# Attention: the two output banks of a step, copied by ScalarE and VectorE instead of by ScalarE alone

## What was changed

The copy of the second `po` bank goes from ScalarE to VectorE, with a semaphore count of its own (`o_ev1`). The next step's first output product and the step's result wait for both counts. VectorE's copy stands, in its program order, at the unit at which ScalarE's stands, behind that unit's maximum.

```diff
-        o_ev, o_ready = count("o_ev", 16, 1), count("o_ready", 16)
+        o_ev, o_ev1, o_ready = count("o_ev", 16, 1), count("o_ev1", 16, 1), count("o_ready", 16)
...
                     def evacuate(s):
                         act.wait_ge(pv_mm.sem, pv_mm.past(i, start[s + 1]))
                         act.wait_ge(o_ready.sem, o_ready.past(i, s))
-                        for j in range(2):
-                            g = nc.scalar.activation(oev[:, j, :, :].rearrange("p c d -> p (c d)"), po[j][:, 0:2 * VW], ACT.Copy)
-                        g.then_inc(o_ev.sem, 1)
+                        nc.scalar.activation(oev[:, 0, :, :].rearrange("p c d -> p (c d)"), po[0][:, 0:2 * VW], ACT.Copy)\
+                            .then_inc(o_ev.sem, 1)
...
                         if x == 0:
                             pe.wait_ge(o_ev.sem, o_ev.past(i, s))
+                            pe.wait_ge(o_ev1.sem, o_ev1.past(i, s))
...
+                dve.sem_inc(o_ev1.sem, o_ev1.credit)
...
+                    def evacuate(s):
+
+                        dve.wait_ge(pv_mm.sem, pv_mm.past(i, start[s + 1]))
+                        nc.vector.tensor_copy(oev[:, 1, :, :].rearrange("p c d -> p (c d)"), po[1][:, 0:2 * VW])\
+                            .then_inc(o_ev1.sem, 1)
+
                     def result(s):

                         dve.wait_ge(o_ev.sem, o_ev.past(i, s + 1))
+                        dve.wait_ge(o_ev1.sem, o_ev1.past(i, s + 1))
...
                         if complete_at(k - 2):
                             largest(k - 2)
+                        if k - (PV_LAG - 1) in start[1:NS]:
+                            evacuate(start.index(k - (PV_LAG - 1)) - 1)
                         if k - PV_LAG in start[1:NS]:
                             result(start.index(k - PV_LAG) - 1)
...
                     lower(NQK - 1)
+                    evacuate(NS - 1)
                     result(NS - 1)
```

## What the kernel has to compute

```python
def fox_attention(q, k, v, f_logit, q_gain, k_gain, f_bias):
    qh = rms_norm(heads(q), q_gain).astype(jnp.float32) * (HEAD_DIM ** -0.5)
    kh = rms_norm(heads(k), k_gain).astype(jnp.float32)
    ...
    for i in range(S // Q_BLOCK):
        s = jnp.einsum('bhqd,bhkd->bhqk', qh[:, :, q0:L], kh[:, :, :L])
        s = s + cum[:, :, q0:L, None] - cum[:, :, None, :L]
        causal = jnp.arange(L)[None, :] <= (q0 + jnp.arange(Q_BLOCK))[:, None]
        p = jax.nn.softmax(jnp.where(causal, s, -jnp.inf), axis=-1)
        outs.append(jnp.einsum('bhqk,bhkd->bhqd', p, vh[:, :, :L]))
```

## Baseline

| what | value |
|---|---|
| time, median of 3 runs | 3708.62 us (3708.59 to 3727.57) |
| profiled execution, own time | 3726.19 us |
| its span | 3724.2 us |
| TensorE (PE) busy, of the span | 3462.9 us (93%) |
| VectorE (DVE) busy | 2263.9 us (61%) |
| ScalarE (ACT) busy | 1872.8 us (50%) |
| GpSimd (POOL) busy | 1603.0 us (43%) |
| in the attention, 2150 to 3340 us: PE / DVE / ACT / POOL busy | 1115.76 / 1062.08 / 876.73 / 1020.17 of 1190.00 us |
| TensorE's granted clock in that stretch | 0.99 |

### Profiler output for the unedited kernel

The page is one execution under the profiler, slowest core; times in us unless marked ns, Lnnn a source line. Parts: engine busy times, 40 slices in busy tenths (PEclk is TensorE's granted clock), DMA queues, the critical chain, the costliest instruction groups (busy, mean ns, idle before and its releaser), DMA issues. The chain is left out here.

```text
span 3724.2 us, 79607 instructions
## 1 busy us (share of the span) xinstructions
PE 3462.9 (93%) x26303; PEld 2100.9 (56%) x26303; DVE 2263.9 (61%) x3713; ACT 1872.8 (50%) x3525; POOL 1603.0 (43%) x1999
## 2 busy tenths in 40 slices
PE   6699999999999998699999599999999999979998
PEld 5444444444444444588888366656656656654454
DVE  6443242424334242688784499888988989974544
ACT  2333232323322222577774377777777767763333
POOL 1021120202021120344553288888888888871222
PEclk9999999999999999699997599999999999999999
DMA  7211111111111112223221220120220202214555
GB/s 284 74 55 63 54 63 54 68 61 54 63 54 63 54 66 72 57 79 82 65 57 31 56 56 20 43 57 8 55 44 19 58 9 55 56 61 158 187 180 186
DMA packets 213134, 268.31 MB, mean 72 GB/s; under 512 B 119322, under 2 KB 165058, under 8 KB 206306
## 3 DMA queue, kind: packets, MB, share of 16 engines
q1 hardware_dynamic: 211001, 262.63, 23.2%
q0 software_dynamic: 704, 0.68, 0.1%
q10 hardware_dynamic: 1040, 0.00, 0.0%
HBM read 166.35 MB, written 96.89 MB: 71 GB/s over the span
## 5 line engine op out<-in xcount | busy, mean ns | idle before, releaser
L1993 ACT ACTIVATE p<-psc,xb,sc 128x512 f32<-128x512 f32 (+3 forms) x1152 | 854.7, 742 | 339.3 <-PE psc L2084 325.1
L1971 POOL TENSOR_TENSOR plo<-p 128x512 f16<-128x512 f32 (+2 forms) x864 | 887.3, 1050 | 155.3 <-ACT p L1993 152.5
L2136 DVE TENSOR_REDUCE mx<-pm 128x1 f32<-128x512 f32 (+3 forms) x1200 | 733.3, 636 | 101.6 <-PE pm L2015 90.1
L2063 PE MATMUL po<-v,p 128*128 128x129 f16 x4224 | 520.2, 220 | 35.9 <-ACT oev L1985 33.9
L2065 PE MATMUL po<-v,plo 128*128 128x65 f16 x4224 | 489.0, 192 | 0.0
L2063 PEld LDWEIGHTS po<-v,p 128*128 128x128 bf16 x4224 | 390.0, 97 | 140.4 <-issue 35.5
L689 POOL CAST stage<-qn 128x512 f16<-128x512 f32 x64 | 39.0, 609 | 990.3 <-DVE qn L579 990.3
L2015 PE MATMUL pm<-ka,qa 128*128 128x512 f16 (+3 forms) x1200 | 441.0, 371 | 3.2 <-DVE mx L2136 3.2
L2065 PEld LDWEIGHTS po<-v,plo 128*128 128x128 f16 x4224 | 379.7, 98 | 103.9 <-issue 0.5
L2082 PE MATMUL psc<-qa,ka 128*128 128x512 f16 (+3 forms) x1152 | 420.2, 365 | 0.0
L2084 PE MATMUL psc<-qb,kb 128*128 128x512 f16 (+3 forms) x1152 | 418.9, 364 | 0.0
(11 more groups left out here) (351 smaller groups left out, 5974.2 us busy)
## 6 DMA issues: line engine op xcount, KB each, us to landing
xt<-in_x SPq DMA_DIRECT2D x36, 512.0 KB
scratch_z<-stage SPq DMA_DIRECT2D x72, 256.0 KB, 2.1
y<-scratch_y SPq DMA_DIRECT2D x35, 512.0 KB
g<-scratch_g SPq DMA_DIRECT2D x35, 512.0 KB
xr<-in_x SPq DMA_DIRECT2D x34, 512.0 KB, 6.0
scratch_qk<-stage SPq DMA_DIRECT2D x64, 256.0 KB, 2.6
scratch_g<-stage SPq DMA_DIRECT2D x64, 256.0 KB, 2.0
out<-o SPq DMA_DIRECT2D x32, 512.0 KB, 3.0
```

What stands on the lines that cost most here:

```text
L1971: nc.gpsimd.tensor_tensor(plo[:, k % NP, 0:w], p32[:, k % NP, 0:w], hi[:, 0:w], ALU.subtract)\
L1993: nc.scalar.activation(p32[:, k % NP, 0:w], psc[k % 2][:, 0:w], ACT.Exp, bias=xb[:, u, b, x // 4:x // 4 + 1], scale=m.sc[:, 0:1]).then_inc ...
L2063: nc.tensor.matmul(o[:, oc:oc + VW], hi[:, c0:c0 + P], v[:, u, x, 0:VW], start=(x == 0 and t % 2 == 0), stop=False, skip_group_check=True)
L2136: nc.vector.tensor_reduce(mx[:, s, t, q:q + 1], pm[g][:, 0, 0:w], AX.X, ALU.max).then_inc(pm_d.sem, 1)
```

## Measured

The kernel now needs 0.95% more time.

With the change the kernel takes 3760.74 us (median of 10 runs, 3740.63 to 3778.29) against 3726.16 us before on the same chips (10 runs). The ratio is 1.0095, 95% interval [1.0066, 1.0124]: slower by 35 us, between 25 and 46 us.

What follows compares the result with a forecast made beforehand. The prediction took TensorE to bound the attention, waiting at 64 step ends for output-bank copies. Restarts 0.55 us later at each, 35 us in all, led to a forecast of 3744 us, range 3712 to 3772.

Steps and rivals of the forecast that it cites:

- That VectorE would be behind at the step ends: At attention step ends, VectorE's second-bank copy stands behind a subtraction and a maximum, so it frees the bank later than now.
- both worked examples: At the 2351.46 and 2375 step ends, TensorE would restart at 2353.50 and 2376.34, 1.26 and 0.36 us later than now.
- The copy's length: VectorE's copy of the second output bank at a step end would take 0.42 us, estimated from a 256-wide PSUM reduction.
- The size for a typical step end: At each of 64 attention step ends TensorE would restart 0.55 us later, 35 us in all, within 23 to 81 us.
- the early case: The 2375 step end, where TensorE would restart only 0.36 us later; the low end of 23 to 81 us over 64.
- The catching up: At step ends a stalled TensorE would let VectorE catch up, a reason for taking 0.55 us each from 23 to 81 us total.
- VectorE's added work as a cost of its own: The second-bank copies would add 27 us of work to VectorE over the attention.
- ScalarE's saved time buys nothing: In the attention, time saved on ScalarE by giving up the second copy gains nothing, since ScalarE waits for TensorE anyway.
- The other side: VectorE reaches its copy as the step's last product ends; 17 us gained, about 3692 us; faster by over 0.5% had chance 0.12.

## Looking back

### Why the prediction of a slower kernel was right, and which term was too small

The cause is lateness, and it is shown. The copy of the second bank stands on VectorE behind a subtraction and a maximum, and TensorE may not start the next step before it. TensorE's waits before an output product grew from 35.9 to 83.0 us, and the attention from 1183.4 to 1227.5 us, with TensorE's own work unchanged. With the same copy moved ahead of the maximum the waits were 48.8 us and the attention 1194.8 us; moved ahead of the subtraction too, 19.8 and 1178.5 us. With ScalarE copying both banks and VectorE making, at 60 of the 64 step ends, an equal copy that no output product waits on, they were 42.0 and 1189.1 us, and the time was that of the kernel before (ratio 0.9999, interval 0.9975 to 1.0022).

- **That VectorE would be behind at the step ends: right, and so were both worked examples.** The sum (start of the maximum, the maximum, the copy, the restart) gave restarts 1.26 and 0.36 us later at two step ends. At the same two the wait went from 0.55 to 1.83 us and from 0.55 to 0.92 us, 1.28 and 0.37 us more.
- **The copy's length: right.** 0.42 us was estimated from a reduction of 256 columns; the 64 copies took 412 ns each, 26.4 us in all.
- **The size for a typical step end: too small.** The forecast took 0.55 us, "toward the early case", because narrower maxima stand before some copies and because a stalled TensorE would let VectorE catch up. The waits grew by 47.1 us, and at 60 step ends, not at the 64 that the sum counted, TensorE has such a wait: 0.79 us each, near the middle of the two examples (0.82). In eight step ends in a row they were 0.74, 1.88, 1.16, 1.88, 1.13, 1.83, 0.92 and 1.00 us. The catching up did not come, and there was nothing to catch up: at these two step ends, with the change, VectorE had stood idle for 0.27 and 0.22 us, waiting for a score tile, one instruction before the subtraction. Its delay is made afresh there by the subtraction and the maximum in front of the copy. The forecast total of 35 us agrees with the measured 35 us (25 to 46), but that agreement to the microsecond is luck: the one profiled pair puts the growth of the waits at 47 us and that of the attention at 44 us, in the upper part of that interval.
- **What was left out: the second signal.** The forecast took the restart 0.13 us after the last copy, as with one signal. With two, TensorE restarted 0.24 us after it at 56 of the 60 step ends and 0.19 us at the other four, with the change and also where ScalarE made both copies. That is 6.1 of the 47.1 us, by the run in which ScalarE made both.
- **VectorE's added work as a cost of its own: no sign of it.** The forecast named its 27 us beside the sum. With equal unwaited copies in the same place the attention grew by 5.7 us, and the 6.1 us of longer waits with two signals cover that.
- **ScalarE's saved time buys nothing: right.** Its busy time in the attention fell from 876.60 to 859.66 us while the kernel became slower.
- **The other side, 17 us gained if VectorE came in time: right as a condition, wrong as a price.** With the copy two instructions earlier VectorE was in time and the waits fell by 16.1 us, but the attention by only 4.9 us: TensorE waited 7.7 us longer for the rows that GpSimd prepares from VectorE's maxima (17.2 to 24.9 us), which VectorE then took later.

The Trainium skill (TensorEngine Tiling (Array Packing), PSUM Bottleneck) advises to use both ScalarE and VectorE for moving results out of PSUM where such copies may become the bottleneck. In this kernel the split brought no gain that the runs show, and what it cost hung on its place: the same split measured ratios of 1.0095, 1.0014 and 0.9993 at three places in VectorE's order.

Why some step ends lose 1.3 us and others 0.4 can be read from the subtraction in front of the copy. At the step end with a wait of 1.83 us it ran from 2367.04 to 2368.49, 1.45 us, while a subtraction of GpSimd ran from 2366.91 to 2367.95; it ended 0.54 us after GpSimd's. At the one with 0.92 us it began 0.05 us before GpSimd's and took 0.68 us, while GpSimd's two in a row from there took 2.52 us; two in a row shortly after the first place took 2.03 us. Of the eight waits in a row above, the three of 1.8 us and more have subtractions of 1.37 to 1.51 us in front, the other five of 0.41 to 0.76 us. With the copy ahead of the maximum alone the waits at the same eight step ends still ran from 0.27 to 1.31 us; with it ahead of the subtraction too, from 0.27 to 0.47 us. So the subtraction makes the difference. What makes it long at some of them is a reading. The Trainium skill (SBUF — State Buffer, SBUF: two separate sides) states that a VectorE instruction with two SBUF inputs and a GpSimd instruction that reads SBUF contend for a shared pair of ports, which the one that starts first holds for its whole instruction. The trace agrees at both step ends: the subtraction that began first kept its time (1.04 us of GpSimd, 0.68 us of VectorE), and the other engine's took longer. No run here takes GpSimd's part away, so this stays a reading.

### What to carry to other kernels

Before half of a drain is handed to a second engine, look in the trace at when that engine reaches the place in its program order, not at how busy it is or how short the copy is: the bank is free when the later of the two gets there. The sum per step end (what stands in front, the copy, the restart) can be made from a few lines of the timeline, and it should be made for all the kinds of step end. Credit for catching up belongs in it only if the trace shows that engine late from earlier work; here it stood idle shortly before. If the split is wanted all the same, the copy goes ahead of the other work of that moment, and what that puts off has to be looked up too.

### What the hardware showed that was not expected

- A second signal to wait for cost TensorE about 0.10 us at a restart here, if it came last: 0.13 us from the end of the last copy with one signal for both banks (2352.11 to 2352.24), 0.24 us with two, both when VectorE's copy gave it (2369.43 to 2369.67) and when ScalarE's did (2339.52 to 2339.76). With two signals of which the other one came last it was 0.13 us again (2340.41 to 2340.54). The Trainium skill (Perfetto Trace Analysis, Identifying Dependency Chains) says that an instruction that waits for several engines may get instructions of their own in front of it for the additional conditions. The traces show one: an `EVENT_SEMAPHORE` of 0.05 us on the line that waits for the second signal, 60 times, which the kernel before has not. With the change it starts at 2369.47, after VectorE's copy, and delays the restart; with the copy two instructions earlier it was over at 2340.17, before ScalarE's copy ended at 2340.41.
- In a list of waits the engine named can be a bystander: 24.3 us stood beside GpSimd's `plo`, and 22.6 us of them (8 waits of 1.83 and 8 of 1.00 us) ended 0.24 us after VectorE's copy, as the 40 waits under VectorE's own name did.
